# Second attention of an encoder trunk: projections in plain fp32, and x loaded ahead of the weights

### Which function is being tuned?

```python
qkv = h @ w_qkv
q, k, v = jnp.split(qkv, 3, axis=-1)
q = rmsnorm(q.reshape(B, rows, GRID_W, HB, DB), q_gain) * (DB ** -0.5)
k = rmsnorm(k.reshape(B, rows, GRID_W, HB, DB), k_gain)
...
s = jnp.einsum('bqhd,brqjhd->bhqrj', qr, kg) + bias[None]
a = jax.nn.softmax(s.reshape(B, HB, GRID_W, kr * NA_COLS), axis=-1)
return jnp.einsum('bhqrj,brqjhd->bqhd', a, vg)
```

### What was edited?

1. **Start.** x is let ahead: SP issues w0, waits for the first part of x, issues w1, waits for the last part, then w2 and w3. PE runs 14 small products on zeros (`warm_pe`) and then the first two chunks interleaved, tile by tile of x. ACT makes all x_hi before the squares; DVE makes the low parts of the first four weight chunks; the sum of squares comes in the midst of the third chunk.
2. **Attention 2 in plain fp32.** Its 24 chunks are raw. Keys: 8 products of 128 x 184. Values: x is held, the chunk moves (128 x 512, and two of 64 x 256 beside each other). Queries: for the own 64 tokens only, by `own_block`, 8 chunks in one go, then a norm of their own on ACT and DVE and four transposes. ACT's casts, POOL's low parts and the side copies of this stage are gone, as are the split of x for it and some of POOL's clearing of buffers; a fill of x_f is new.
3. **Ring.** All raw chunks, from attention 2's first on, share 31 places in one order.

```diff
-            _stage(("kqv", _l), [DT] * (3 * DT), False)
+            _stage(("kqv", _l), [DT] * (3 * DT), _l == 1)
...
-N_SPLIT = FIRST["wo", 1]
-KQ_ORDER = [("kq", 0), ("v", 0), ("kq", 1), ("v", 1)] + [("kq", t) for t in range(2, DT)] + [("v", 2)]
+N_SPLIT = FIRST["kqv", 1]
+KQ_ORDER = ([("kq", 0), ("v", 0), ("kq", 1), ("v", 1)] + [("kq", t) for t in range(2, DT)] + [("v", 2)],
+            [("k", 0), ("v", 0), ("q", 0), ("k", 1), ("v", 1)] + [("k", t) for t in range(2, DT)])
...
-BY_DVE = set(range(FIRST["in", 1], FIRST["kqv", 1]))
+BY_DVE = set(range(RING)) | set(range(FIRST["in", 1], FIRST["kqv", 1]))
...
-RAW_PLACES = ([("spare", i) for i in range(SPARE)] + [(i, part) for part in range(3) for i in _free]
-              + [(i, part) for part in range(3) for i in _held])
-N_FREE = SPARE + 3 * len(_free)
+_ring = [_triple(N_ATTN - RING_WIN + r) for r in range(RING_WIN)]
+RAW_PLACES = ([(i, 0) for i in _ring] + [(i, part) for i in _ring for part in (1, 2)]
...
+        def warm_pe(pe):
+            pe.wait_ge(warm_set, 1)
+            for _ in range(WARM):
+                pe.matmul(ps[:, B_WARM, 0:P], inv_rms[:, 0:P], inv_rms[:, 0:P], start=True,
+                          stop=True)
...
+            high(0, 0, 4)
+            lows(0, 0, 4)
+            high(0, 4, 6)
+            high(1, 0, 6)
+            lows(0, 4, 6)
+            lows(1, 0, 6)
+            for u in range(2):
+                high(u, 6, DT)
+                lows(u, 6, DT).then_inc(chunk_done, 1)
...
+                mm = pe.matmul(ps[:, key_bank(t), 0:W], w[:, k * P:(k + 1) * P], x_f[:, k, 0:W],
+                               start=k == 0, stop=k == DT - 1)
...
+                    k, w = 2 * c + kk, raw_of(n0 + c)[:, kk * HALF:(kk + 1) * HALF]
+                    pe.matmul(ps[:, first, :], x_f[:, k, 0:P], w, start=k == 0, stop=k == DT - 1)
+                    for e in range(2):
+                        mm = pe.matmul(ps[e * O:(e + 1) * O, second, 0:STEP], x_f[:, k, P:XF],
+                                       w[:, e * STEP:(e + 1) * STEP], start=k == 0,
+                                       stop=k == DT - 1)
...
+        def queries_b_pe(pe):
+            pe.wait_ge(own_x_ready, DT)
+            for k in range(DT):
+                n = KQV[1, "q", 0] + k
+                weights_wait(pe, n)
+                own_block(pe, n, 0, Q_BANK, HALF, x_o[:, k, :], k == 0, k == DT - 1
+                          ).then_inc(chunk_done, 1)
...
+            act.wait_ge(chunk_done, KQV[1, "q", 0] + DT)
+            act.activation(square[0][:], ps[:, Q_BANK, :], ACT.Square).then_inc(q_squared, 1)
+            act.wait_ge(q_summed, 1)
...
-            kq_pe(pe, 1, 0, 0)
-            kq_pe(pe, 1, 0, 1)
-            values_pe(pe, 1, 0, range(2))
+            key_b_pe(pe, 0)
+            values_proj_b_pe(pe, 0)
             turn_inv_pe(pe, 1)
             head_sums_pe(pe, 1, 0)
-            kq_pe(pe, 1, 1, 0)
-            kq_pe(pe, 1, 1, 1)
-            values_pe(pe, 1, 1, range(2))
+            queries_b_pe(pe)
+            key_b_pe(pe, 1)
+            turn_queries_b_pe(pe)
+            values_proj_b_pe(pe, 1)
             for t in range(DT):
                 scores_b_pe(pe, t)
                 if t + 1 < DT:
                     head_sums_pe(pe, 1, t + 1)
                 if t + 2 < DT:
-                    kq_pe(pe, 1, t + 2, 0)
-                    kq_pe(pe, 1, t + 2, 1)
+                    key_b_pe(pe, t + 2)
...
-            split_hi(act, n0 + 3)
             norm_act_end(act, 5)
-            for which in range(2):
-                side_b_act(act, 0, which)
-                split_hi(act, n0 + RING + which)
             head_square_act(act, 1, 0)
-            for n in range(KQV[1, "v", 0], v_done(1, 0)):
-                split_hi(act, n + 2)
-            values_act(act, 1, 0)
+            values_b_act(act, 0)
             head_rsqrt_act(act, 1, 0)
-            split_hi(act, KQV[1, "kq", 1] + RING - 1)
...
+            query_norm_act(act)
...
                 exps_b_act(act, t)
                 if t + 1 < DT:
                     head_rsqrt_act(act, 1, t + 1)
-                split_hi(act, KQV[1, "kq", 2] + 2 * (t + 1))
-                if t + 2 < DT:
-                    side_b_act(act, t + 2, 0)
...
-                if m < DT:
-                    act.wait_ge(x_in[m // 2], 16)
-                    norm_act_high(act, 0, m)
-                if m in (1, 3, 5, 7):
-                    split_hi(act, m // 2)
-                if m >= 2:
-                    norm_act_square(act, 0, m - 2)
+            for m in range(DT):
+                act.wait_ge(x_in[m // 2], 16)
+                norm_act_high(act, 0, m)
+                if m == 0:
+                    split_hi(act, 0)
+                if m == 5:
+                    split_hi(act, 1)
...
-            for n in range(RING):
-                stream(n)
+            stream(0)
+            sp.wait_ge(x_in[0], 16)
+            stream(1)
+            sp.wait_ge(x_in[DT // 2 - 1], 16)
+            stream(2)
+            stream(3)
...
-                if N_SPLIT <= n < N_SPLIT + N_FREE:
-                    continue
                 stream(n)
-                if beside <= n < beside + N_FREE:
-                    stream(N_SPLIT + n - beside)
...
-                    pool.memset(q_b[:], 0.0)
...
-                if n == FIRST["out", 2] + RING:
-                    pool.wait_ge(chunk_done, FIRST["out", 2])
-                    pool.memset(v_b[:], 0.0).then_inc(v_pads_set, 1)
...
+            pool.memset(x_f[:, :, W:XF], 0.0).then_inc(pads_set, 1)
...
+                if m == 1:
+                    split_lo(dve, 0)
+                if m == 5:
+                    split_lo(dve, 1)
+            for m in range(DT):
                 norm_dve_add(dve, 0, m)
+                if m == 0:
+                    split_lo(dve, 2)
+            split_lo(dve, 3)
```

More of the change, by code:

```diff
@@ L54 @@
 FAST = 256
-XB = W + FAST
+XF = 3 * O
 ROWS_T = ROWS // 2
@@ new lines, in values_proj_b_pe @@
+        def values_proj_b_pe(pe, part):
+            n0, (first, second) = KQV[1, "v", part], V_BANKS_B[part]
+            for c in range(DT // 2):
+                weights_wait(pe, n0 + c)
+                for kk in range(2):
+                    k, w = 2 * c + kk, raw_of(n0 + c)[:, kk * HALF:(kk + 1) * HALF]
[4 more added lines that the diff above has]
+                                       stop=k == DT - 1)
+                mm.then_inc(chunk_done, 1)
```

452 lines of the change are left out of this document (253 added, 199 removed).

### What did one profiled run look like?

The page is one execution under the profiler, slowest core; times in us unless marked ns, Lnnn a source line. Parts: engine busy times, 40 slices in busy tenths (PEclk is TensorE's granted clock), DMA queues, the critical chain, the costliest instruction groups (busy, mean ns, idle before and its releaser), DMA issues.

```text
span 1131.5 us, 15102 instructions; the slowest of 8 cores (1121.0 to 1131.5 us)
## 1 busy us (share of the span) xinstructions
PE 1057.8 (93%) x5705; PEld 875.0 (77%) x5705; DVE 581.4 (51%) x1122; ACT 525.3 (46%) x974; POOL 285.4 (25%) x135
## 2 busy tenths in 40 slices
PE   2999999999999999988999999987999989779998
PEld 1788888888888888666899999986999988675332
DVE  4522222222211124887658996778998666682001
ACT  4422222222232244667557765677766545453101
POOL 2444444443444554223000000000000017550000
PEclk9999999999999999999999999998999989888887
DMA  7323222222233432233339765765775859948995
GB/s 217 94 94 93 93 93 93 94 77 77 76 93 103 135 115 85 85 103 103 117 120 317 259 215 179 234 208 168 253 246 155 254 171 305 324 135 283 338 325 213
DMA packets 58615, 190.64 MB, mean 168 GB/s; under 512 B 6960, under 2 KB 7856, under 8 KB 58544
## 3 DMA queue, kind: packets, MB, share of 16 engines
q1 hardware_dynamic: 56032, 184.41, 51.6%
q10 hardware_dynamic: 2512, 5.28, 1.6%
HBM read 189.40 MB, written 0.26 MB: 168 GB/s over the span
## 4 chain that ended last, share of the span: by engine, by line
PE 74%; DVE 12%; ACT 5%; DMA 4%; issue 3%; POOL 1%; ACTq 0%; DVEq 0%; SPq 0%
PE ps L506 16%; PE ps L514 11%; PE ps L518 11%; PE ps L513 11%; PE ps L1696 8%; PE ps L507 7%; DMA w_raw<-in_w 3%; DVE w_lo L474 2%; PE ps L1086 2%; PE ps L1088 2%; PE ps L1087 2%; DVE q_b L1526 2%; DMA h<-in_x 1%; PE ps L975 1%; POOL w_lo L474 1%
## 5 line engine op out<-in xcount | busy, mean ns | idle before, releaser
L474 POOL TENSOR_TENSOR w_lo<-w_raw,w_hi 128x1024 fp32r<-128x1024 f32 (+2 forms) x124 | 280.4, 2272 | 402.6 <-ACT w_hi L469 402.3
L469 ACT CAST w_hi<-w_raw 128x1024 fp32r<-128x1024 f32 (+2 forms) x286 | 269.5, 957 | 212.1 <-PE ps L518 186.4
L513 PE MATMUL ps<-x_hi,w_hi 128*128 128x512 f32 x416 | 167.9, 404 | 20.1 <-DVE x_lo L599 20.1
L474 DVE TENSOR_TENSOR w_lo<-w_raw,w_hi 128x1024 fp32r<-128x1024 f32 (+2 forms) x162 | 174.6, 1099 | 6.8 <-ACT w_hi L469 6.6
L506 PE MATMUL ps<-xw,w_hi 128*128 128x368 f32 x544 | 166.0, 378 | 5.1 <-DVE w_lo L474 3.7
L514 PE MATMUL ps<-x_lo,w_hi 128*128 128x512 f32 x416 | 167.6, 403 | 0.0
L518 PE MATMUL ps<-x_hi,w_lo 128*128 128x512 f32 x416 | 162.9, 395 | 0.0
L507 PE MATMUL ps<-xw,w_lo 128*128 128x184 f32 x544 | 138.5, 255 | 0.0
L506 PEld LDWEIGHTS ps<-xw,w_hi 128*128 128x128 f32 x544 | 108.4, 199 | 6.2 <-DVE w_lo L474 4.2
L513 PEld LDWEIGHTS ps<-x_hi,w_hi 128*128 128x128 f32 x416 | 78.9, 190 | 43.4 <-ACT w_hi L469 13.8
L507 PEld LDWEIGHTS ps<-xw,w_lo 128*128 128x128 f32 x544 | 110.1, 202 | 0.2
(11 more groups left out here) (217 smaller groups left out, 1656.7 us busy)
## 6 DMA issues: line engine op xcount, KB each, us to landing
w_raw<-in_w SPq DMA_DIRECT2D x261, 512.0 KB, 5.4
w_raw<-in_w SPq DMA_DIRECT2D x48, 384.0 KB, 3.8
w_raw<-in_w SPq DMA_DIRECT2D x48, 320.0 KB, 3.5
w_spare<-in_w SPq DMA_DIRECT2D x21, 512.0 KB, 12.1
bias_a<-in_bias_a ACTq DMA_DIRECT2D x16, 192.0 KB, 4.8
h<-in_x ACTq DMA_DIRECT2D x4, 512.0 KB, 14.5
bias_b<-in_bias_b SPq DMA_DIRECT2D x1, 736.0 KB, 6.7
gate_row<-in_gate_row SPq DMA_DIRECT2D x2, 128.0 KB, 7.0
```

Source lines behind the costliest of these rows:

```text
L469: act.copy(w_buf[i][1][:, 0:size], w_buf[i][0][:, 0:size]).then_inc(hi_ready, 1)
L474: eng.tensor_tensor(w_buf[i][2][:, 0:size], w_buf[i][0][:, 0:size], w_buf[i][1][:, 0:size].bitcast(F32), ALU.subtract).then_inc(done, 1)
L513: pe.matmul(ps[:, bank, :], hi, x[0], start=first, stop=False)
```

### How long did it take before?

| | |
|---|---|
| median of 3 runs | 1130.41 us (1130.37 to 1233.11) |
| profiled execution, own time | 1133.26 us |
| its span, core 0 (the slowest) | 1131.5 us |
| spans of the 8 cores | 1121.0 to 1131.5 us |
| granted clock, die 0 and die 1 | 0.972 and 0.985 |
| PE busy over the span | 1057.8 us (93%) |
| DVE, ACT, POOL busy | 581.4, 525.3, 285.4 us |
| HBM read | 189.40 MB, 168 GB/s mean |

### What was expected?

The prediction took TensorE work, three quarters of the chain, as the bound, with waits at start and attention 2. Terms −10 − 4 + 4.5 − 25.5 = −35 gave 1098 us profiled, 1095 median; range 1083 to 1117.

### What happened to the run time?

The edit saved 2.7% of the run time.

The changed kernel is faster: the ratio to the kernel before is 0.9732, with a 95% interval of 0.9695 to 0.9769. The median of its six runs is 1105.07 us (1095.74 to 1172.7), that of the kernel before 1130.39; runs in a slower state (one die over 1% longer than the other, at a lower clock) count in these medians, but not in the ratio. The profiled execution took 1102.43 us, 30.8 less than the one before (1133.26).

What follows compares the result with a forecast made beforehand.

Steps and rivals of the forecast that it cites:

- loop: Attention 2's loop over eight head pairs: 63 us would fall to 37.4, −25.5, bounds −30 to −7.
- prelude: Attention 2 before its loop, 37 us: casts vanish, PE's work stays, transposes and norm waits come; +4.5, between +1 and +9.
- start: Beginning of the kernel: x lands earlier, so PE starts sooner; −10 us, between −5 and −13.
- middle: From 37 to about 905 us: untouched by the change, 0.
- end of the third feed-forward: End of the second out-projection: transfer wait and slow DVE add go, w_lo rests stay; −4 us, between −1.5 and −4.5.
- own layers: Layers after attention 2's loop, on the core's own tokens: same matmuls and chunks, 0, with +2 above.
- the values': Values' products in the prelude: 16 row blocks of 0.93 + 0.46 us, 22.3 us together.
- The floor by transfers: End of the kernel: weight chunks at 329 GB/s, 1.59 us each, allow no end before 1087 us.
- the rival on the transfers: Attention 2 to the end: slower transfers set the end; nothing won below 259 GB/s, about 1165 us at 223; chance 0.04.
- The rival on the clock: Prelude and loop: low clock from the first fp32 product, about 1103 us, or 1111 with a half-clock loop; chance 0.17.
- the rule that was weighed: TensorE's clock: a die whose third core starts dense matmuls goes to 13/16 and stays there while the load lasts.

Runs made afterwards that it cites:

- run 2: Changed kernel with the four first weight chunks issued at once, not held back for x: 31st chunk at 186.5 us instead of 183.8.
- run 3: Changed kernel with ACT and DVE in the old order at the start, first four low parts on GpSimd: 31st chunk at 190.2 us, 6.4 later.
- run 1: Changed kernel without its 14 warm-up products: 31st chunk at 183.7 us, against 183.8 with them.
- run 8: Changed kernel with the values' products grouped by width instead of by turns: prelude 35.2 us instead of 40.0, cores end at 1081.2 to 1088.2.
- run 7: Changed kernel with the products of keys 2 to 7 made twice: loop 48.3 us on all cores, 14.6 more.
- run 4: Changed kernel with GpSimd kept busy in the loop by 28 subtractions of 128x512: loop 39.3 us instead of 33.7 at full clock.
- run 5: Changed kernel with GpSimd kept busy in the loop by 14 longer instructions of 128x1104: loop 34.9 us.
- run 6: Changed kernel with only half of the sums for keys of head pairs 2 to 7: loop 29.5 us, 4.2 less; six cores ended at 1082 to 1089.
- run 12: The changed kernel measured once more, unaltered: ratio to the kernel before 0.9753 (0.9709 to 0.9798), median 1105.1 us.

### Why was the prediction right, and where it was not?

Sign and range were right. The largest term, the loop, came out to 0.1 us, but by two errors that cancel. Against the profiled execution 35 us were forecast to go and 30.8 went. Term by term, slowest core against slowest core (core 0 before, core 4 after); the prelude is counted from attention 2's first product here, as the forecast's 37 us were, and not from its sum of squares:

| step | forecast | measured |
|---|---|---|
| start | −10 | 194.0 to 184.4: −9.6 |
| middle | 0 | +0.8 |
| end of the third feed-forward | −4 | 149.6 to 144.6: −5.0 |
| prelude | +4.5 | 36.4 to 42.6: +6.2 |
| loop | −25.5 | 62.9 to 37.5: −25.4 |
| own layers | 0 | 100.7 to 103.1: +2.4 |

- **Start.** The size held by luck, the working did not. It priced 48 products at 0.233 us, full clock, and saw the gain in x landing earlier. The first products ran at about half clock, up to 18 us, and x first gave 2.7; the order of ACT and DVE, which the prediction passed over in a sentence, gave 6.4 (runs 2 and 3). That the warm-up lies where PE has nothing to do held (run 1).
- **End of the third feed-forward.** Median over the cores −3.3, against −4. The forecast had the low parts w_lo stay in the chain of waits there; on core 4 they left it too, with the transfer and DVE's add, and from 885 to 921 us it is PE's products alone:

```profile
by line: PE ps L512 63.1%; PE ps L513 27.8%; PE ps L1542 7.0%; PE ps L653 1.2%; PE ps L1555 1.2%
```

- **Prelude.** The failed term is the values': 16 × 1.39 = 22.3 was forecast, 16 × 1.64 = 26.2 measured (core 4, 1.05 + 0.58 in run 8's fence). The error is that both prices came from rows in which PE repeats one shape; the change lets it alternate between two, and that costs 0.33 a turn (run 8). The 3.9 did not show in full, since the forecast had also put in about 3 for a clock that falls, and the prelude kept 1.00. Keys (2.52) and queries (7.04, forecast 7.4) were about as priced. The query norm shows only 3.4 us after the last query, most of it beneath key 1.
- **Loop.** −25.4 against −25.5 is luck in its size: at full clock a step took 4.9 and not 5.4, and the loop 33.7 and not 37.4; on the slowest core 0.81, which this term did not price, gave the difference back. The reason given held: the old step was DVE's chain with the query's pieces stretched by GpSimd, each to the end of a low part (run 7). Brought back into the changed kernel, where these pieces are gone, GpSimd's work costs only 1 to 6 us (runs 4 and 5). What the prediction left unsaid is that PE stood close behind: with the queries' product still in the step the loop would have stopped at about 48 (run 7).
- **Own layers and the end.** The floor by transfers was put at 1087, and cores at full clock ended at 1087.3 in the median. The rates held: 328 to 337 GB/s in the prelude, 307 and more thereafter, so the rival on the transfers fell, in the run with 31 places. What failed is the step "own layers 0", with PE last by 10 us on the clock that the trace before had shown: the level came earlier. Before, core 0 had 0.81 from 1040 us on, 9 us into this stretch; core 4 now has it from 969 us on, and 9 us of such work at 0.81 are, as an estimate from these figures, 2.1 of the 2.4. Before, a core at 0.81 lost little against the other die, where transfers paced PE: 100.3 against 96.4 us. After the change it is 103.1 against 94.0, and the loop is 3.4 longer too.
- **The rival on the clock** was given 0.17 and 1103 us, nearer to the 1105.07 measured than the forecast. Its mechanism was half right: 0.81 came in the loop, not with the first fp32 product, so the prelude never paid for it; and half clock in the loop did not come.

On the rule that was weighed: within each die two cores had 0.81 and two 1.00 in the profile after, and all four of one die in the profile before. The Trainium skill, "TensorE: Matmul & The Clock Gate", Part 1, has the whole die fall to 13/16. Level and persistence agree (0.8125 from 969 us to the end, but for a short spell at half clock on core 0); the extent does not, and the measurement decides: pairs of cores.

What went missing of the 35 us is thus named, to 0.2: 1.7 in the prelude, by the values' products; 2.4 in the own layers, by the clock; 0.8 in the middle, where cores differ by more than that; 0.5 in start and loop; less 1.0 that the third feed-forward gave beyond the forecast. Beyond that, what the attention saves further (runs 6, 8) is given back at the end on every core whose clock is full, because the last chunk lands no earlier.

### What carries over to other kernels?

When an edit takes waits from an engine, the engine's clock becomes part of the price: the cores of the kernel before ended 4 us apart with and without 0.81 (medians of its dies), those of the changed one 10. Look for the limit that stands next behind the one you remove: in the old loop DVE's chain took 10 us a step and PE's work about 7, so both had to shrink to reach 4.9. Price an instruction from a row with the same neighbours, not only the same shape, and look at which core is bound by what before you save more on an engine: behind PE's path stood a transfer floor only 10 us away, and three experiments ended on it.

### What did the runs show of the hardware?

- Products of two widths of held x by turns (128 and 64 columns) cost 1.64 us a turn, the same products grouped by width 1.31.
- A DVE operation whose operands are all in SBUF waits for the end of the GpSimd instruction that is under way (0.35 became 1.43, and in the old loop all 83 stretched pieces ended 0.07 to 0.09 us behind a low part); with an operand in PSUM it does not (0.34 to 0.35).
- The level of 0.81 comes to pairs of cores (0 and 1, 2 and 3, 4 and 5, 6 and 7), other ones from one execution to the next and in other stretches (mostly from 557 to 565 us or from 969 to 977 us on); in two of nine profiles that show it (the kernel before and run 12) both pairs of one die have it, in the others one pair of a die.
- After a warm-up of 14 products on zeros that ended at 6.5 us, 4 to 5 us ahead of the first product, the clock fell to half at 8 to 11 us; with 36, which reached up to the first product, it stayed full on six of eight cores, worth 1.1 to 1.5 us.
